# GpSimd instead of SyncE issues the late-stage loads into weight slots 1, 3, 5 and 7

## The chip, the cores and the metric

The kernel runs on the 8 cores of one Trainium2 chip. Every core computes 64 of the 512 positions, from a window that ends at its own positions. No core waits for another. The metric is the device time of the slowest core, in microseconds. Cores 0 to 3 are one die, cores 4 to 7 the other.

## The reference

One layer of a streaming encoder on x (1 x 512 x 2048), all float32:

```python
mod = silu(c) @ ada_w + ada_b                       # 2048 -> 6 * 2048
h = rms_norm(x, g1) * (1 + sc1) + sh1
z = h @ w_in + b_in                                 # x_rnn, g_rnn, x_pool, gates
ya = rg_lru(causal_dwconv(x_rnn)) * gelu(g_rnn)     # 8 heads of 256
yb = multiscale_pool(x_pool)
merged = gate_a * (ya @ proj_a) + gate_b * (yb @ proj_b)
x = x + gt1 * (merged @ w_out)
h = rms_norm(x, g2) * (1 + sc2) + sh2
up = causal_dwconv(h @ w_up)                        # 2 * 5632 wide
x = x + gt2 * ((silu(u_act) * u_lin) @ w_down)
return rms_norm(x, final_g)
```

All weights are read once by every core: 368 MB per core, against few positions. The recurrence needs the whole window, the rest only the core's own positions and a few before them.

## The kernel before, in words

All weights pass through one stream of 349 units, nearly all of 1 MiB (128 partitions of 2048 numbers). `stream()` writes the order of the units out: first the modulation weights (`ada`) and the recurrent branch (`x`, `g`), then, from unit 124 on, the **late stage** of 225 units: `gr` and `xp` (the gelu gate and the pooling branch), four rounds of `gb`, `ga`, `pb`, `pa`, then `wo`, then eleven groups `ua`, `ul` (up projection) with `dn` (down projection) of the group before behind them. The last fourteen units are `ua(10,2)`, `ua(10,3)`, four `ul(10,k)`, four `dn(9,k)`, four `dn(10,k)`.

A unit is loaded into a slot of `raw`. `slots()` gives each unit its slot: in the late stage the nine slots 0 to 8 in turn, whatever the unit is. `raw_at[key]` keeps the slot, how many loads the slot has had, and the unit that sat in it before (`before`). The first late unit, `gr(1,0)`, has slot 5, `gr(1,1)` slot 6, `gr(1,2)` slot 7, `gr(1,3)` slot 8, then `xp(0,0)` to `xp(0,3)` slots 0 to 3, `xp(1,0)` slot 4 and so on. The last five units, `dn(9,3)` and `dn(10,0)` to `dn(10,3)`, have slots 0 to 4.

SyncE (SP) issues every one of these loads, in the order of the stream (`load`, in `block.sync`): it waits until the unit before in that slot has been used (`used`: for the TensorE the semaphore `unit_done` or `pe_summed`, for the VectorE `mac`), then it issues the load, which adds 16 to the slot's semaphore `raw_in`. A wait holds all later loads back too, those into other slots among them.

Every unit but `ada`, `g` and `dn` then takes three steps, each engine in the order of the stream. ScalarE (ACT) rounds the unit to a high part (`w_hi`, L840). VectorE (DVE) subtracts it (`w_lo`, L1138), in the place of the raw data. TensorE (PE) multiplies 12 times (`three`, L568 to L570) and adds 1 to `unit_done`; only then is the slot free. A `dn` unit is multiplied as it is (`down`, L717), once `uf` of its group is made, which needs the last `ul` unit of that group.

GpSimd (POOL) sets a few constants at the start, waits for `h_lo_ready`, clears `z`, and then does nothing until the four `out_sb` multiplications at the end.

Of the kernel before, what the change touches and what calls it, by code (L numbers as in the profile page):

```python
# [46 lines left out]
HALF = AC // P  # L47


SLOTS = 13  # L50
LATE_HI = 9
G_SLOT = LATE_HI + 1
# [42 lines left out]
def on_pe(i, q):  # L95

    return q in (PE_EARLY if i < EARLY else PE_LATE)
# [7 lines left out]
def chunks():  # L105

    c = [("gr", 0), ("gr", 1), ("xp", 0), ("xp", 1), ("gr", 2), ("gr", 3)]
    for n in range(NQ):
        c += [("gb", n), ("ga", n), ("pb", n), ("pa", n)]
    c += [("wo", n) for n in range(NQ)]  # L110
    for g in range(GROUPS):
        c += [("ua", g), ("ul", g)]
        if g:
            c += [("dn", g - 1)]
    return c + [("dn", GROUPS - 1)]


def units_of(chunk):

    name, n = chunk  # L120
    own = [(name, n, k) for k in range(2 if name == "pb" else 4)]
    return [("pw", 0, 0)] + own if chunk == ("gb", 0) else own
# [10 lines left out]
def stream():  # L133


    s = []
    for i in range(EARLY):
        for q in range(AQ):
            s += [("ada", i, q)]
            if (i, q) in FIRST_HALVES:  # L140
                s += [FIRST_HALVES[i, q]]
    s += [("x", 0, 1)]
    for h in range(HEADS):
        ada = [("ada", i, q) for i, q in ada_of(h)]
        keys = period_keys(h)
        s += ada[:1] + keys[:1] + ada[1:3] + keys[1:2] + ada[3:5] + keys[2:3] + ada[5:] + keys[3:]
    for chunk in chunks()[1:]:
        s += units_of(chunk)
    return s


def slots():

    units = stream()
    late_from = units.index(units_of(chunks()[1])[0])
    heads_from = units.index(("ada", EARLY, 0))
    raw, hi, loads, last = {}, {}, [0] * SLOTS, {}  # L160
    turns = {"ada": 0, "x": 0, "late": 0, "hi": 0}

    def pick(ring, name):
        turns[name] += 1
        return ring[(turns[name] - 1) % len(ring)]

    for u, key in enumerate(units):
        late = u >= late_from
        if u == late_from:
            turns["late"], turns["hi"] = turns["ada"] % len(ADA_SLOTS), 0  # L170
        if key[0] == "g":
            slot = G_SLOT
        elif late:
            slot = pick(range(LATE_HI), "late")
        elif key[0] == "ada":
            slot = pick(ADA_SLOTS if u >= heads_from else ADA_SLOTS + (G_SLOT,), "ada")
        else:
            slot = pick(X_SLOTS, "x")
        loads[slot] += 1
        raw[key] = slot, loads[slot], last.get(slot)  # L180
        if key[0] == "g":
            hi[key] = slot, last.get(slot)
        last[slot] = key
        if key[0] not in ("ada", "g", "dn"):
            slot = pick(LATE_HI_ORDER if late else EARLY_HI, "hi")
            hi[key] = slot, last.get(slot)
            last[slot] = key
    return raw, hi
# [16 lines left out]
def build(nc):  # L205
    def dram(name, shape, kind="ExternalInput"):
        return nc.dram_tensor(name, shape, F32, kind=kind).ap()
# [7 lines left out]
    w_of = {  # L215
        "ada": dram("ada_w", [len(BLOCKS), AQ, P, UNIT]),
        "x": dram("w_x", [HEADS, 2, P, UNIT]),
        "g": dram("w_lru", [HEADS, 1, P, UNIT // 2]),
        "gr": dram("w_gr", [NQ, 4, P, UNIT]),
        "xp": dram("w_xp", [NQ // 2, 4, P, UNIT]),  # L220
        "pw": dram("w_pool", [1, 1, P, UNIT]),
        "ga": dram("w_ga", [NQ, 4, P, UNIT]),
        "gb": dram("w_gb", [NQ, 4, P, UNIT]),
# [10 lines left out]
    units = stream()  # L234
    raw_at, hi_at = slots()
# [11 lines left out]
    with ctx:  # L247
        def sem(name):
            return ctx.enter_context(nc.semaphore(name))
# [11 lines left out]
        raw, _ = at("raw", [P, LATE_HI + 2, UNIT], F32, 0)  # L261
        w_lo, _ = at("w_lo", [P, LATE_HI + 2, UNIT], F32R, 0)
        w_hi, o = at("w_hi", [P, SLOTS - LATE_HI, UNIT], F32R, 4 * UNIT * LATE_HI)


        h_hi, o2 = at("h_hi", [P, NT, WIN], F32R, o)
        hi_f, _ = at("hi_f", [P, NT, WIN], F32, o)
        h_lo, o3 = at("h_lo", [P, NT, WIN], F32R, o2)
        lo_f, _ = at("lo_f", [P, NT, WIN], F32, o2)
# [19 lines left out]
        rows, _ = at("rows", [P, 2, MC], F32, o3)  # L289
# [92 lines left out]
        def over(cols, n):  # L382

            return cols.unsqueeze(2).broadcast_to([P, cols.shape[1], n])
# [41 lines left out]
        def used(key):  # L426

            name, a, b = key
            if name == "ada":
                return (pe_summed, pe_units.index((a, b)) + 1) if on_pe(a, b) else (mac, macs_before(a, b + 1))  # L430
            return unit_done, w_at[key] + 1

        def loaded(key, j=0):

            return (last_half_in, 16) if j else (raw_in[raw_at[key][0]], 16 * raw_at[key][1])

        def split_of(key):

# [8 lines left out]
        def halves(key):  # L447

            n, parts = w_of[key[0]].shape[3], 2 if key == w_keys[-1] else 1
            return [slice(j * n // parts, (j + 1) * n // parts) for j in range(parts)]  # L450
# [6 lines left out]


        raw_in = [sem(f"raw_in{k}") for k in range(LATE_HI + 2)]
        last_half_in = sem("last_half_in")  # L460
        hi_made, lo_made, unit_done = sem("hi_made"), sem("lo_made"), sem("unit_done")
        params_in, consts_in, x_in = sem("params_in"), sem("consts_in"), [sem(f"x_in{q}") for q in range(NQ)]
# [33 lines left out]
        @block.sync  # L496
        def _(sp):
            def load(key):
                slot, _, before = raw_at[key]
                if before:  # L500
                    sp.wait_ge(*used(before))
                for j, half in enumerate(halves(key)):
                    sp.dma_start(raw[:, slot, half], w_of[key[0]][key[1], key[2], :, half]).then_inc(loaded(key, j)[0], 16)

            sp.dma_start(par[:], params).then_inc(params_in, 16)
            for q in range(NQ):
                qs = slice(q * QT, (q + 1) * QT)
                load(units[q])
                sp.dma_start(xT[:, qs], x_t[q]).then_inc(x_in[q], 16)
            sp.dma_start(const[:], consts).then_inc(consts_in, 16)  # L510
            for key in units[NQ:]:
                load(key)
                if key == ("gr", 2, 0):

                    sp.wait_ge(unit_done, w_at[("x", HEADS - 1, 1)] + 1)
                if key in (("gr", 3, 0), ("gr", 3, 2), ("gb", 0, 1), ("gb", 0, 3)):
                    n = (("gr", 3, 0), ("gr", 3, 2), ("gb", 0, 1), ("gb", 0, 3)).index(key)
                    sp.dma_start(gate_b_in[:, 4 * n:4 * n + 4], gate_bias[:, 4 * n:4 * n + 4]).then_inc(bias_in[n], 16)
                if key == ("gb", 0, 0):

                    sp.wait_ge(rec_kept, HEADS)
                    sp.dma_start(par_ffn[:], params_ffn).then_inc(ffn_in, 16)
                if key == ("gb", 1, 0):

                    sp.wait_ge(pooled_lo_made, len(WINDOWS))
                    sp.dma_start(x_own[:], x_own_t).then_inc(x_own_in, 16)
            for n in range(0, NQ, 2):
                sp.wait_ge(out_made, n + 1)
                sp.dma_start(out_t[:, n * QT:(n + 1) * QT], out_sb[:, n * QT:(n + 1) * QT]).then_inc(out_done, 16)
            sp.wait_ge(out_done, 16 * NQ)  # L530


        @block.gpsimd
        def _(pool):
            pool.memset(ones[:], 1.0).then_inc(const_ready, 1)
            pool.memset(token[:], 1.0).then_inc(token_set, 1)
            pool.memset(eps[:], EPS).then_inc(eps_set, 1)
            pool.memset(ident[:], 0.0).then_inc(const_ready, 1)
            pool.wait_ge(const_ready, 2)
            pool.affine_select(out=ident[:], in_=ident[:], compare_op=ALU.not_equal, fill=1.0, base=0,  # L540
                               pattern=[[-1, P]], channel_multiplier=1).then_inc(const_ready, 1)
            pool.wait_ge(const_ready, 3)
            pool.tensor_tensor(both[:], ident[:, 0:OWN], ident[:, OWN:], ALU.add).then_inc(const_ready, 1)


            pool.wait_ge(h_lo_ready, NT)
            pool.memset(z[:, :, 0:PAD], 0.0).then_inc(pads_ready, 1)

            for n in range(NQ):

                ts = slice(QT * n, QT * (n + 1))
                pool.wait_ge(x3_made, n + 1)
                pool.tensor_tensor(out_sb[:, ts], x2[:, ts, EXT - OWN:], over(col("g_out", QT * n, QT), OWN), ALU.mult
                                   ).then_inc(out_gained, 1)
# [1060 lines left out]
```

## Time and profile before

| | us |
|---|---|
| median of 3 runs (1117.1 to 1119.26) | 1117.11 |
| profiled execution: span of the slowest core (2) | 1127.6 |
| profiled execution: span of the fastest core (3) | 1121.6 |
| PE busy on core 2 | 979.2 |
| DVE busy on core 2 | 809.7 |
| ACT busy on core 2 | 597.9 |
| POOL busy on core 2 | 3.8 |

The profiled execution was timed by its spans alone: its slowest core took 1127.6 us, 10.5 us more than the median of the runs. The mean rate of the DMA queues over the span was 328 GB/s. The shares of the page are means over the whole span; the sections of the page are a table of busy tenths in 40 slices of 28.2 us each, the queues, the chain that ended last, the costliest groups of instructions, and the DMA issues with the median time from issue to landing.

### The profile page before, as it was taken

Reading aid. Unit: us, or ns where it says so; the run is one execution under the profiler, and the core shown is the slowest. Engines: PE = TensorE matmul, PEld = TensorE weight load, DVE = VectorE, ACT = ScalarE, POOL = GpSimd, SP = SyncE. Lnnn points to the kernel's source line nnn. Section 1 sums busy time; section 2 is a strip of 40 time slices with the busy share of each in tenths; the row PEclk is TensorE's granted clock in tenths of the full one; section 3 lists DMA queues with packets and bytes.
Section 4 is the critical chain, followed back from the end, with each engine's and each line's share of the span. In section 5 each row is a group of like instructions: output and inputs, shape, how many; then the busy total and the mean of one; then the engine's idle time right before and its main releaser. Section 6 shows DMA issues by size and latency. Waiting matters only on the chain.

```text
span 1127.6 us, 11058 instructions; the slowest of 8 cores (1121.6 to 1127.6 us)
## 1 busy us (share of the span) xinstructions
PE 979.2 (87%) x4312; PEld 571.0 (51%) x4312; DVE 809.7 (72%) x848; ACT 597.9 (53%) x542; POOL 3.8 (0%) x15
## 2 busy tenths in 40 slices
PE   4649689999999677999999989999898889888987
PEld 1106367777777344565555545554354335444553
DVE  2456388898898858987888877796667566656673
ACT  2132345656556658866666666674445433544452
POOL 0000000000000000000000000000000000000000
PEclk9758699999999898989999999999998889888989
DMA  9999999999999979999999999999999999999994
GB/s 287 334 337 336 334 336 284 338 333 339 336 333 330 333 259 331 331 331 334 339 340 337 337 339 336 339 338 331 337 347 333 336 343 338 336 339 342 330 336 174
DMA packets 53280, 369.38 MB, mean 328 GB/s; under 512 B 5836, under 2 KB 7788, under 8 KB 9196
## 3 DMA queue, kind: packets, MB, share of 16 engines
q1 hardware_dynamic: 52940, 368.41, 97.1%
q8 instruction: 34, 0.56, 0.2%
q10 hardware_dynamic: 288, 0.26, 0.1%
q14 instruction: 18, 0.15, 0.0%
HBM read 368.12 MB, written 0.52 MB: 327 GB/s over the span
## 4 chain that ended last, share of the span: by engine, by line
DMA 26%; PE 21%; DVE 8%; ACT 5%; issue 2%; DVEq 0%; ACTq 0%
DMA raw<-w_ua 15%; PE ps L568 7%; PE ps L570 6%; PE ps L569 6%; DVE w_lo L1138 6%; ACT w_hi L840 4%; DMA raw<-w_gb 4%; DMA raw<-w_wo 2%; DMA raw<-w_ga 2%; DMA raw<-w_pa 2%; DMA raw<-w_dn 2%; PE ps L717 1%; PE ps L733 0%; ACT L960 0%; PE ps L736 0%
## 5 line engine op out<-in xcount | busy, mean ns | idle before, releaser
L1138 DVE TENSOR_TENSOR w_lo<-raw,w_hi 128x2048 fp32r<-128x2048 f32 (+1 forms) x209 | 467.9, 2248 | 133.8 <-ACT w_hi L840 133.2
L840 ACT ACTIVATE w_hi<-raw 128x2048 fp32r<-128x2048 f32 (+1 forms) x209 | 391.7, 1881 | 254.9 <-DMA raw<-w_ua 92.7
L569 PE MATMUL ps<-w_hi,h_hi 128*67 128x512 f32 (+2 forms) x704 | 286.6, 407 | 0.0
L570 PE MATMUL ps<-w_lo,h_hi 128*67 128x512 f32 (+2 forms) x704 | 286.5, 407 | 0.0
L568 PE MATMUL ps<-w_hi,h_hi 128*67 128x512 f32 (+1 forms) x480 | 199.1, 415 | 52.9 <-DVE w_lo L1138 52.5
L1152 DVE SCALAR_TENSOR_TENSOR acc<-raw,cact,acc 128x1024 f32<-128x1024 f32 x92 | 118.0, 1283 | 63.8 <-DMA raw<-ada_w 62.1
L570 PEld LDWEIGHTS ps<-w_lo,h_hi 128*67 128x67 f32 (+2 forms) x704 | 100.8, 143 | 70.4 <-issue 9.2
L569 PEld LDWEIGHTS ps<-w_hi,h_hi 128*67 128x67 f32 (+2 forms) x704 | 101.4, 144 | 61.7 <-issue 7.3
L568 PEld LDWEIGHTS ps<-w_hi,h_hi 128*67 128x67 f32 (+1 forms) x480 | 68.8, 143 | 115.6 <-DVE w_lo L1138 72.9
L568 PE MATMUL ps<-w_hi,h_lo 128*66 128x512 f32 (+1 forms) x224 | 92.6, 413 | 24.0 <-DVE w_lo L1138 24.0
L574 PE MATMUL ps<-h_hi,w_lo 128*128 128x512 f32 x256 | 104.4, 408 | 7.9 <-DVE h_lo L1131 4.8
L575 PE MATMUL ps<-h_hi,w_hi 128*128 128x512 f32 x256 | 101.4, 396 | 0.0
L576 PE MATMUL ps<-h_lo,w_hi 128*128 128x512 f32 x256 | 101.3, 396 | 0.0
L593 PE MATMUL ps<-raw,cact 128*32 128x512 f32 x352 | 54.7, 708 | 31.6 <-DMA raw<-ada_w 27.4
L717 PE MATMUL ps<-raw,uf 128*64 128x512 f32 x352 | 80.8, 599 | 0.7 <-DMA raw<-w_dn 0.7
L574 PEld LDWEIGHTS ps<-h_hi,w_lo 128*128 128x128 f32 x256 | 49.1, 192 | 32.7 <-issue 12.6
L568 PEld LDWEIGHTS ps<-w_hi,h_lo 128*66 128x66 f32 (+1 forms) x224 | 32.1, 143 | 52.3 <-DVE w_lo L1138 30.7
L576 PEld LDWEIGHTS ps<-h_lo,w_hi 128*128 128x128 f32 x256 | 49.0, 192 | 10.8
L575 PEld LDWEIGHTS ps<-h_hi,w_hi 128*128 128x128 f32 x256 | 49.2, 192 | 9.6
L846 ACT ACTIVATE sums<-ps 128x512 f32<-128x512 f32 x12 | 7.1, 593 | 84.5 <-PE ps L601 84.5
L717 PEld LDWEIGHTS ps<-raw,uf 128*64 128x64 f32 x352 | 23.1, 136 | 44.0 <-issue 39.9
L593 PEld LDWEIGHTS ps<-raw,cact 128*32 128x32 f32 x352 | 8.0, 116 | 57.4 <-DMA raw<-ada_w 39.5
(166 smaller groups left out, 775.9 us busy)
## 6 DMA issues: line engine op xcount, KB each, us to landing
raw<-ada_w SPq DMA_DIRECT2D x96, 1024.0 KB, 19.6
raw<-w_ua SPq DMA_DIRECT2D x44, 1024.0 KB, 19.7
raw<-w_ul SPq DMA_DIRECT2D x44, 1024.0 KB, 21.2
raw<-w_dn SPq DMA_DIRECT2D x43, 1024.0 KB, 18.8
raw<-w_x SPq DMA_DIRECT2D x16, 1024.0 KB, 18.2
raw<-w_gr SPq DMA_DIRECT2D x16, 1024.0 KB, 13.5
raw<-w_gb SPq DMA_DIRECT2D x16, 1024.0 KB, 19.8
raw<-w_ga SPq DMA_DIRECT2D x16, 1024.0 KB, 20.1
```

Of the source, the lines that this page charges most:

```text
L568: pe.matmul(out, a_lo, b_hi, start=start, stop=False)
L569: pe.matmul(out, a_hi, b_hi, start=False, stop=False)
L570: return pe.matmul(out, a_hi, b_lo, start=False, stop=stop)
L574: pe.matmul(out, w_l, b_hi, start=start, stop=False)
L575: pe.matmul(out, w_h, b_hi, start=False, stop=False)
L576: return pe.matmul(out, w_h, b_lo, start=False, stop=stop)
L593: mm = pe.matmul(ps[j * TILE:(j + 1) * TILE, ada_bank(i)], small["cact"][:, t:t + 1].broadcast_to([P, TILE]), w[:, j * MC:(j + 1) * MC], s ...
L717: mm = pe.matmul(ps[half, DOWN_BANK + n], uf[:, g % 2, t], down_weights(key, t), start=g == 0 and t < 2, stop=g == GROUPS - 1 and t >= QT - 2)
L840: act.activation(hi, full, ACT.Copy).then_inc(hi_made, 1)
L846: act.activation(sums[:], ps[:, ada_bank(i)], ACT.Copy).then_inc(sums_kept, 1)
L1138: v.tensor_tensor(lo, full, hi.bitcast(F32), ALU.subtract).then_inc(lo_made, 1)
L1152: v.scalar_tensor_tensor(s, w, c, s, ALU.mult, ALU.add).then_inc(mac, 1)
```

## The change

100 of the 225 late loads, those whose slot is 1, 3, 5 or 7, are taken out of SP's program and put into GpSimd's, behind the clearing of `z`, in the same order and with the same waits for their own slot. Each of the four slots has a second semaphore for them, since a semaphore's count now has to follow the loads of one engine. Who consumes the units, and in what order, stays. The other 125 late loads and all the smaller ones stay on SP.

```diff
+LATE_POOL_SLOTS = (1, 3, 5, 7)
...
-        loads[slot] += 1
-        raw[key] = slot, loads[slot], last.get(slot)
+        n = by_pool if late and slot in LATE_POOL_SLOTS else loads
+        n[slot] += 1
+        raw[key] = slot, n[slot], last.get(slot), n is by_pool
...
-            return (last_half_in, 16) if j else (raw_in[raw_at[key][0]], 16 * raw_at[key][1])
+            slot, n, _, from_pool = raw_at[key]
+            return (last_half_in, 16) if j else (pool_raw_in[slot] if from_pool else raw_in[slot], 16 * n)
...
+        pool_raw_in = {k: sem(f"pool_raw_in{k}") for k in LATE_POOL_SLOTS}
...
             def load(key):
-                slot, _, before = raw_at[key]
+                slot, _, before, from_pool = raw_at[key]
+                if from_pool:
+                    return
...
+            for key in units:
+                slot, _, before, from_pool = raw_at[key]
+                if not from_pool:
+                    continue
+                if before:
+                    pool.wait_ge(*used(before))
+                for j, half in enumerate(halves(key)):
+                    pool.dma_start(raw[:, slot, half], w_of[key[0]][key[1], key[2], :, half]).then_inc(loaded(key, j)[0], 16)
```

**Where the late stage begins.** On SP the program before reads, from `gr(0,3)` on:

```order
L503 DMA raw<-w_gr 128x2048 [waits unit_done]
L503 DMA raw<-w_gr 128x2048 [waits mac]
L503 DMA raw<-w_gr 128x2048 [waits pe_summed]
L503 DMA raw<-w_gr 128x2048 [waits unit_done] x2
L503 DMA raw<-w_xp 128x2048 [waits mac]
L503 DMA raw<-w_xp 128x2048 [waits pe_summed]
L503 DMA raw<-w_xp 128x2048 [waits mac] x2
L503 DMA raw<-w_xp 128x2048 [waits pe_summed]
L503 DMA raw<-w_xp 128x2048 [waits unit_done] x3
```

These are `gr(0,3)`, `gr(1,0)`, `gr(1,1)`, then `gr(1,2)` and `gr(1,3)` (the x2), and the eight `xp` units. On SP the changed program reads, from `gr(0,3)` on:

```order
L509 DMA raw<-w_gr 128x2048 [waits unit_done]
L509 DMA raw<-w_gr 128x2048 [waits pe_summed]
L509 DMA raw<-w_gr 128x2048 [waits unit_done]
L509 DMA raw<-w_xp 128x2048 [waits mac] x2
L509 DMA raw<-w_xp 128x2048 [waits pe_summed]
```

These are `gr(0,3)`, `gr(1,1)`, `gr(1,3)`, then `xp(0,0)` and `xp(0,2)`, and `xp(1,0)`. On GpSimd the changed program reads, from the clearing of `z` on:

```order
L553 MEMSET z 128x2x3 [waits h_lo_ready]
L562 DMA raw<-w_gr 128x2048 [waits mac]
L562 DMA raw<-w_gr 128x2048 [waits unit_done]
L562 DMA raw<-w_xp 128x2048 [waits pe_summed]
L562 DMA raw<-w_xp 128x2048 [waits mac]
L562 DMA raw<-w_xp 128x2048 [waits unit_done] x2
```

These are, behind `z`, `gr(1,0)`, `gr(1,2)`, `xp(0,1)`, `xp(0,3)`, and `xp(1,1)` with `xp(1,3)`. What moved: `xp(0,1)` and `xp(0,3)` stand behind the wait of `gr(1,2)` alone, no longer behind that of `gr(1,3)` as well.

**Where it ends.** On SP the program before reads, from the units `ua(10,k)` on:

```order
L503 DMA raw<-w_ua 128x2048 [waits unit_done] x4
L503 DMA raw<-w_ul 128x2048 [waits unit_done] x4
L503 DMA raw<-w_dn 128x2048 [waits unit_done] x7
L503 DMA raw<-w_dn 128x1024 [waits unit_done]
L503 DMA raw<-w_dn 128x1024
L529 DMA out_t<-out_sb 128x256 [waits out_made] x2
```

The two rows of 1024 are the halves of `dn(10,3)`. On SP the changed program reads, from `ua(10,0)` and `ua(10,2)` on:

```order
L509 DMA raw<-w_ua 128x2048 [waits unit_done] x2
L509 DMA raw<-w_ul 128x2048 [waits unit_done] x2
L509 DMA raw<-w_dn 128x2048 [waits unit_done] x4
L509 DMA raw<-w_dn 128x1024 [waits unit_done]
L509 DMA raw<-w_dn 128x1024
L535 DMA out_t<-out_sb 128x256 [waits out_made] x2
```

Its `ul` units are `ul(10,0)` and `ul(10,2)`, its four whole `dn` units `dn(9,0)`, `dn(9,2)`, `dn(9,3)` and `dn(10,1)`. On GpSimd the changed program reads, from `ua(10,1)` and `ua(10,3)` on:

```order
L562 DMA raw<-w_ua 128x2048 [waits unit_done] x2
L562 DMA raw<-w_ul 128x2048 [waits unit_done] x2
L562 DMA raw<-w_dn 128x2048 [waits unit_done] x3
L568 TENSOR_TENSOR out_sb<-lo_f,par 128x256 [waits x3_made] x4
L249 UNCONDITIONAL_BRANCH
```

Its `ul` units are `ul(10,1)` and `ul(10,3)`, its `dn` units `dn(9,1)`, `dn(10,0)` and `dn(10,2)`. What moved: behind `ul(10,2)` SP had nine loads, and has five now; the other four are in the other queue.

## Rows read from the trace of the kernel before

**Rows 1.** The page: span, busy shares, DMA queue of SP
```profile
span 1127.6 us, 11058 instructions; the slowest of 8 cores (1121.6 to 1127.6 us)
...
GB/s 287 334 337 336 334 336 284 338 333 339 336 333 330 333 259 331 331 331 334 339 340 337 337 339 336 339 338 331 337 347 333 336 343 338 336 339 342 330 336 174
...
q1 hardware_dynamic: 52940, 368.41, 97.1%
```

**Rows 2.** Busy time by stretch: columns us, engines with counts, PEclk, DMA share, GB/s
```profile
400.00:420.00 20.00, 16.61 (x77) 8.32 (x77) 10.31 (x7) 12.20 (x14) 0.00 (x0) 0.91 0.68 224
440.00:460.00 20.00, 16.21 (x75) 10.16 (x74) 18.81 (x14) 16.61 (x20) 0.00 (x0) 1.00 1.00 338
600.00:700.00 100.00, 91.69 (x403) 51.60 (x402) 82.50 (x61) 63.71 (x43) 0.00 (x0) 1.00 1.00 336
```

**Rows 3.** Issues of L503 in 391:395, 402:405 and 410:412
```profile
L503 SPq DMA_DIRECT2D raw<-w_gr x1: 328/328/328, 393.7 to 393.7; - x1
...
L503 SPq DMA_DIRECT2D raw<-w_gr x1: 328/328/328, 403.9 to 403.9; - x1
...
L503 SPq DMA_DIRECT2D raw<-w_gr x1: 328/328/328, 411.7 to 411.7; - x1
...
DMA to landing us min/median/max: 6.1/6.1/6.1
```

**Rows 4.** The same 20 us on cores 1, 3 and 4
```profile
400.00:420.00 20.00, 16.35 (x75) 8.18 (x68) 11.77 (x8) 12.00 (x14) 0.00 (x0) 0.91 0.72 239
...
400.00:420.00 20.00, 14.05 (x71) 7.63 (x69) 8.87 (x6) 16.71 (x18) 0.00 (x0) 0.95 0.92 331
...
400.00:420.00 20.00, 16.15 (x83) 8.33 (x81) 10.24 (x7) 15.05 (x17) 0.00 (x0) 1.00 0.82 258
```

**Rows 5.** Spans and mean granted clock of cores 1 to 4
```profile
core 1: 1127.3 us, clock 0.929
core 2: 1127.6 us, clock 0.932
core 3: 1121.6 us, clock 0.939
core 4: 1126.0 us, clock 0.939
```

**Rows 6.** Issue to landing, L503 in 446:456 and in 600:700
```profile
DMA to landing us min/median/max: 11.5/12.1/12.7
...
DMA to landing us min/median/max: 18.3/20.3/21.8
```

**Rows 7.** ACT and PE in order of time, 1070 to 1122
```profile
1092.92 1.92 ACT L840 ACTIVATE w_hi<-raw 128x2048 fp32r<-128x2048 f32 x1 [0.96 <-DMA raw<-w_ul]
...
1100.32 1.94 PE L717 MATMUL ps<-raw,uf 128*64 128x512 f32 x8
...
1108.17 1.94 PE L717 MATMUL ps<-raw,uf 128*64 128x512 f32 x8 [0.22 <-DMA raw<-w_dn]
1110.62 1.94 PE L717 MATMUL ps<-raw,uf 128*64 128x512 f32 x8 [0.51 <-DMA raw<-w_dn]
...
1118.29 2.00 PE L733 MATMUL ps<-both,rows 128*128 128x64 f32 x16
```

**Rows 8.** Busy time by stretch at the end
```profile
1110.00:1112.00 2.00, 1.49 (x10) 0.48 (x8) 0.00 (x0) 0.60 (x1) 0.00 (x0) 1.00 0.60 242
1112.00:1114.00 2.00, 2.00 (x14) 1.17 (x12) 0.37 (x2) 0.60 (x1) 0.00 (x0) 1.00 0.18 74
```

**Rows 9.** The page: costliest groups: out<-in, count, busy us, mean ns, idle before
```profile
L1138 DVE TENSOR_TENSOR w_lo<-raw,w_hi 128x2048 fp32r<-128x2048 f32 (+1 forms) x209 | 467.9, 2248 | 133.8 <-ACT w_hi L840 133.2
L840 ACT ACTIVATE w_hi<-raw 128x2048 fp32r<-128x2048 f32 (+1 forms) x209 | 391.7, 1881 | 254.9 <-DMA raw<-w_ua 92.7
```

More of the change, by code:

```diff
@@ L159, in slots @@
     heads_from = units.index(("ada", EARLY, 0))
-    raw, hi, loads, last = {}, {}, [0] * SLOTS, {}
+    raw, hi, loads, by_pool, last = {}, {}, [0] * SLOTS, [0] * SLOTS, {}
     turns = {"ada": 0, "x": 0, "late": 0, "hi": 0}
```

## The prediction

> **What bounds the kernel.** I read the page first. Its queue section says that one queue, SP's, took 97.1% of the 16 DMA engines' time, and its row of GB/s stands at 330 to 347 in nearly every slice [rows 1]. The stretches say the same: in 600:700 the DMA share is 1.00 at 336 GB/s, while PE is busy 92% and DVE 83% [rows 2]. The costliest groups agree: ACT idles ahead of its rounding for loads, and DVE idles for ACT [rows 9]. So the kernel is a stream of bytes at the rate the memory gives, and a change to who issues the loads can act in three places only: where that stream has a hole, where the bytes are out but work is left, and in the rate itself.
>
> The reader should then look for the hole. The slice at 395 to 423 us moves 259 GB/s [rows 1], and the stretch 400:420 has a DMA share of 0.68 and 224 GB/s [rows 2]. It lies where the late stage begins. SP issued one load at 393.7, the next at 403.9 and the next at 411.7 [rows 3]. By the program's order the first is gr(1,1), the second gr(1,2), which waits for the unit before in slot 7, and the third gr(1,3), which waits for slot 8; four xp loads whose slots were free by then stood behind them. The load at 411.7 landed 6.1 us later, which is what a load takes with nothing ahead of it in the queue [rows 3]; in the steady stretch it takes 20.3 us [rows 6].
>
> The end is the second place. ACT takes up the last ul unit at 1092.92, as soon as it has landed, and PE begins the down products at 1100.32. From there to the last transposes at 1118.29 PE waits for loads only 0.22 and 0.51 us [rows 7]. The bytes run out at about 1111 (242 GB/s, then 74) [rows 8]. So the tail is a chain on PE as much as a wait for bytes: whatever makes the last ul units late by some time, makes the end late by that time.
>
> **The unit of account.** 1 MiB at 337 GB/s (the rate between 336 and 338 of [rows 2]) is 1.049/337 = 3.11 us.
>
> **Term 1, the hole.** GpSimd has its own queue of waits. At 403.9, when slot 7 is free, it issues gr(1,2) and at once xp(0,1) and xp(0,3), whose slots 1 and 3 held modulation units; SP meanwhile still stands at gr(1,3) until 411.7. Two loads more are then in the hole: 2 x 3.11 = 6.2 us of transfer. The hole of core 2 is 20 x (337 - 224)/337 = 6.7 us, so both fit. What is it worth to the slowest core? By [rows 4] the hole is 5.8 us on core 1, 0.4 on core 3 and 4.7 on core 4; taken off the spans of [rows 5] (on core 2 the 6.2 that can be filled), these become 1121.5, 1121.4, 1121.2 and 1121.3. That the spans fall together so well says that the hole is paid in full at the end, and that the slowest core would gain 1127.6 - 1121.5 = 6.1 us. Bounds: 0 if something else holds GpSimd, 6.7 if all is filled. The value is -6.1.
>
> Part is given back. A slot comes free only when PE has used its unit, and the loads moved forward are used no earlier. At 446:456 the time to landing is down to 11.5 [rows 6], against 6.1 with an empty queue: 5.4 us of queue is left there. Taking 6.1 out of it leaves the queues empty for 0.7 us. +0.7.
>
> **Term 2, the two queues.** Before, loads land in the order of use. With two queues on the same 16 engines they land in each queue's own order. No row shows two full queues side by side; the bounds are that the engines go by time of issue (nothing changes) and that one queue is drained ahead of the other. I take equal turns, the middle. GpSimd has 4/9 of the loads and gets half of the rate, so it runs ahead, SP's loads come later than now, and since the units are used in order, SP's are what all wait for. In the middle of the stage that costs nothing: the engines move the same bytes, and some 20.3/3.11 = 6 loads are under way, so neither stream of waits runs dry. It costs at the end. Behind ul(10,2), an SP load, nine loads stand now, in either queue or order. After the change five stand behind it in SP's queue, and of GpSimd's four between none (all sent by then) and four are left. With equal turns I count two: ul(10,2) lands when 7 loads are left, not 9, so 2 x 3.11 = 6.2 us nearer to the end of the bytes. Bounds 0 and 4 x 3.11 = 12.4. ul(10,3) follows it through ACT (1.9), DVE (2.2, [rows 9]) and PE as before. The down products hang on that, and are then bound by PE alone, so their 0.22 + 0.51 = 0.7 us of waiting goes. Term: +6.2 - 0.7 = +5.5.
>
> **Term 3, what issuing from GpSimd costs.** SP issues a load in 0.328 us [rows 3]. POOL is idle throughout the late stage, and a late issue by 1 or 2 us hides behind the 12 us or more that a load has until it lands [rows 6]; only the two in the hole are not covered. No row prices a load of GpSimd. The lower bound is 0, or less if a second queue keeps the engines fuller than share 1.00, which [rows 2] leaves no room for; the upper is 0.1 us of engine time per load, a third of an issue, for 100 loads: 10 us. The nearest row is the share of 1.00 at a rate the eight cores all have, which speaks for the memory as the limit and so for near 0. I take 0.01 us x 100 = +1.
>
> Here a rule stands against the change. In the row, DVE's subtraction of 2048 elements takes 2248 ns, 1.1 ns an element, 209 times [rows 9]. The Trainium skill, SBUF — State Buffer, section Who interferes with whom, says that transfers issued from GpSimd need it to write descriptors, and that VectorE in a two-port mode shuts GpSimd out for a whole instruction; it also says that tensor_tensor has no such mode. By the second sentence, the sum stays; if it did not hold, each issue could wait for one instruction, which is the fourth rival.
>
> **The sum.** -6.1 + 0.7 + 5.5 + 1 = +1.1 us on the profiled span of 1127.6. That span is 10.5 us over the median of 1117.11; I carry the difference over as it is, since hole and tail are not longer under the profiler by any row: 1117.1 + 1.1 = 1118.2.
>
> **Rivals.**
>
> B, the hole without the tail: the engines serve the two queues nearly by time of issue, or the tail has slack that I don't see. Then -6.1 + 0.7 + 1 - 0.7 = -5.1: 1112.0. For it: the full queue of 20.3 us gives the order time to even out. Against it: PE's tail is chained with 0.73 us of waiting in 18 [rows 7].
>
> C, slower, by unequal turns: one queue gets clearly less than the other at each engine. From a share of about 0.4 to 0.6 on, the units of the weaker queue come last throughout and four loads stand on the wrong side of ul(10,2): term 2 is 12.4 - 0.7 = 11.7, the sum +7.3: 1124.4. For it: nothing in the profile excludes it, as SP's queue had the engines to itself [rows 1]. Against it: nine slots in turn hold the faster queue to at most four loads ahead.
>
> D, slower, by a held GpSimd: each of its issues waits for a DVE instruction of 2.2 us. That costs 2.2 in the hole and 2.2 at the last GpSimd load before ul(10,3): +1.1 + 4.4 = +5.5: 1122.6.
>
> E, the hole isn't filled: GpSimd is itself held at 403.9, or the xp slots are not free. Then term 1 and its give-back go: 5.5 + 1 = +6.5: 1123.6. Against it: slots 1 and 3 held ada units whose last use PE and DVE had behind them by about 401.
>
> **Chances.** Forecast 0.40, B 0.25, C 0.18, D 0.09, E 0.08. A difference of 0.2% (2.2 us) is what a measurement tells from no change. The forecast's own spread puts 0.08 of its 0.40 below, 0.22 within and 0.10 above; B gives 0.23 below and 0.02 within; D 0.02 within and 0.07 above; C and E lie above. Faster 0.31, same 0.26, slower 0.43. The range reaches from B with a hole filled whole (1111.5) to C with some of term 3 (1127); that leaves out the upper part of term 3. The forecast's own range is 1114.5 to 1121.5.
>
> **What would show it.** Term 1: in 400:420 the rate of core 2 goes from 224 to over 300 GB/s, and two GpSimd issues of w_xp stand near 404. Its give-back: the share in 440:470 falls below 1.00. Term 2: to landing, GpSimd's loads take clearly less than SP's (some 9 against 20 us), and ACT's idle time for loads falls on units of SP. At the end, the time from the last bytes to the end of the span grows by about 5 us. Term 3: in 600:1100 the rate stays at 336 to 339; each 1% less is 7 us. If both queues land alike, term 2 is wrong and B holds; if the rate is under 334, term 3 is; if SP's loads take over 25 us, C.

## The result, and the profile after

The changed kernel took 1125.57 us in the median of 4 runs (1122.91 to 1128.46); the kernel before, run beside it, 1117.98 us (1117.1 to 1119.26). The ratio is 1.0065, with a 95% interval of 1.0051 to 1.0079: slower by 7.3 us. The forecast was +1.1 us, 1118.2 us. Some executions of any version run some per cent longer, with the cores of a die at a lower granted clock: the medians in us further down include them, ratios and mean core spans leave them out.

One caution before the rows are read. The profiled span after is shorter than the 1127.6 us of [rows 1], though the timed runs say the opposite. The profiled execution before was itself a long one: 10.5 us over its median. So below the kernel after is read against a second profile of the kernel before, taken in the first batch of experiments (its slowest core spans 1118.1 us). The page of the kernel after begins:

```profile
span 1122.2 us, 11058 instructions; the slowest of 8 cores (1114.6 to 1122.2 us)
...
GB/s 284 341 342 338 338 338 303 336 341 336 335 339 332 335 310 314 311 337 338 338 343 337 338 343 338 337 343 339 340 337 339 337 339 340 336 341 340 334 341 135
...
q1 hardware_dynamic: 38540, 263.55, 69.6%
q0 software_dynamic: 14400, 104.86, 27.3%
```

Two queues now carry what one did, 69.6 + 27.3 = 96.9% of the engines' time against 97.1% in [rows 1]. The slice that read 259 reads 310, but the two behind it, which read 331, now read 314 and 311. From the 18th slice on the rate is as before. The stretches of core 2 say the same, in the columns of [rows 2]:

```profile
400.00:420.00 20.00, 14.02 (x61) 7.50 (x60) 8.30 (x5) 14.08 (x16) 2.10 (x4) 0.82 0.89 304
420.00:440.00 20.00, 15.12 (x57) 9.24 (x58) 15.23 (x11) 17.34 (x17) 1.06 (x2) 0.75 0.93 308
440.00:470.00 30.00, 26.65 (x121) 16.36 (x120) 28.61 (x26) 25.70 (x30) 2.12 (x4) 1.00 0.94 313
600.00:700.00 100.00, 94.30 (x415) 55.25 (x413) 79.26 (x56) 62.32 (x44) 7.67 (x15) 0.97 1.00 339
```

The hole is filled (304 GB/s, against 224 in the first profile of the kernel before and 285 on this core in the second), and in 440:470 the share is below 1.00. GpSimd's instructions in order of time show who filled it:

```profile
373.24 0.72 POOL L562 DMA_DIRECT2D raw<-w_gr  x1 [225.88 <-DVE acc L1167]
400.32 0.54 POOL L562 DMA_DIRECT2D raw<-w_gr  x1 [26.36 <-PE ps L585]
400.85 1.04 POOL L562 DMA_DIRECT2D raw<-w_xp  x2
```

The last two rows are gr(1,2) and behind it xp(0,1) and xp(0,3), as the prediction had it. The first row, gr(1,0) at 373.24, is one that the prediction did not price. In the steady stretch 600:1000 of core 2 the landing times, with the ACT waits, are first for GpSimd's loads, then for SP's:

```profile
  ACT w_hi L855: 2.9, 3
...
DMA to landing us min/median/max: 10.6/12.5/16.2
```
```profile
  ACT w_hi L855: 100.8, 32
...
DMA to landing us min/median/max: 9.2/18.5/26.2
```

GpSimd's land in 12.5 us and SP's in 18.5, where one queue took 20.3 [rows 6]; of ACT's waits, 32 are for SP's loads and 3 for GpSimd's. That is what engines that take turns between the two queues would do.

### The profile page after: what moved, and what is told of

Its sections match the earlier page's. It is cut to its first block, busy times and chain, and to the rows that moved or that the text cites. A ratio compares the mean times of both kernels' runs of the same rounds, so it can differ in the third digit from the quotient of the medians.

```text
span 1122.2 us, 11058 instructions; the slowest of 8 cores (1114.6 to 1122.2 us)
## 1 busy us (share of the span) xinstructions
PE 979.4 (87%) x4312; PEld 573.6 (51%) x4312; DVE 804.7 (72%) x848; ACT 591.1 (53%) x542; POOL 56.9 (5%) x115
## 3 DMA queue, kind: packets, MB, share of 16 engines
q1 hardware_dynamic: 38540, 263.55, 69.6%
q0 software_dynamic: 14400, 104.86, 27.3%
## 4 chain that ended last, share of the span: by engine, by line
PE 29%; DMA 17%; DVE 10%; ACT 4%; issue 1%; DVEq 0%; ACTq 0%
DMA raw<-w_ua 9%; PE ps L583 9%; PE ps L584 8%; PE ps L585 8%; DVE w_lo L1153 8%; DMA raw<-w_ul 4%; ACT w_hi L855 4%; PE ps L732 2%; DMA raw<-w_gb 2%; DMA raw<-w_ga 2%; PE ps L751 0%; PE ps L748 0%; DVE lo_f L1341 0%; ACT L975 0%; DVE var L1251 0%
## 5 line engine op out<-in xcount | busy, mean ns | idle before, releaser
L1153 DVE TENSOR_TENSOR w_lo<-raw,w_hi 128x2048 fp32r<-128x2048 f32 (+1 forms) x209 | 463.2, 2246 | 119.1 <-ACT w_hi L855 118.5
L855 ACT ACTIVATE w_hi<-raw 128x2048 fp32r<-128x2048 f32 (+1 forms) x209 | 386.1, 1875 | 225.0 <-DMA raw<-w_ua 77.6
L1303 DVE TENSOR_TENSOR shift_b<-tap_sum,ps 128x4 f32<-128x4 f32 x22 | 3.4, 156 | 58.9 <-PE ps L751 58.9
```

What stands on the lines that cost most here:

```text
L855: act.activation(hi, full, ACT.Copy).then_inc(hi_made, 1)
L1153: v.tensor_tensor(lo, full, hi.bitcast(F32), ALU.subtract).then_inc(lo_made, 1)
```

## The experiments

The kernel before was timed again beside each batch: 1121.11, 1118.75 and 1126.01 us in the medians of batches 1 to 3. Since single cores scatter more than the effects, I also give for each kernel the mean of its eight core spans, as a difference to the kernel before of the same batch. The restricted versions all change one line of the changed kernel; after the first, its new form alone is shown. Each batch ran on a chip of its own.

**Batch 1: the start, the end, the rate.** First the kernel before, unedited, for a second profile.

> The kernel before, unchanged, profiled again. Theory A (the hole at 400:420 is smaller in most executions than in the profiled one, so that filling it is worth little, and what is left of the sum is the tail): the slowest core's span is near 1115 to 1118 instead of 1127.6, and the rate of its slowest cores in 400:420 is near 300 GB/s instead of 224. Theory B (the hole is always there and the loss of the change comes from elsewhere): span 1125 or more with a rate near 230 in 400:420. Ratio 1.000 by either.

Measured: ratio 0.9995 [0.9971, 1.002], the same. Each theory has one of its signs: the slowest core spans 1118.1 us, as A has it, and moves 236 GB/s in 400:420, as B has it; the others move 274 to 344.

The first 12 late units alone keep the change:

```diff
-        n = by_pool if late and slot in LATE_POOL_SLOTS else loads
+        n = by_pool if late and slot in LATE_POOL_SLOTS and u < late_from + 12 else loads
```

> GpSimd issues only the loads in slots 1, 3, 5 and 7 among the first 12 late units; all others are SP's. This is term 1 alone. If the hole is worth what the prediction said: 5 us faster, about 1112.5. Theory A: within 2 us of before, 1116 to 1119. A cost that lies in the start itself (queues shorter at 440:460): 2 us or more slower.

Measured: 1125.12 us, ratio 1.0022 [0.9991, 1.0053], mean core span +2.1 us. A gain of 5 us would be a ratio of 0.9955, well outside the interval. The loss itself is not clear of the noise in the ratio.

All but the last 27 units keep the change:

```diff
+        n = by_pool if late and slot in LATE_POOL_SLOTS and u < len(units) - 27 else loads
```

> GpSimd issues slots 1, 3, 5 and 7 as in the change, but the last 27 units are all SP's again, so that the last ul and dn units are loaded in the order of use. The tail theory (term 2 makes the loss): 1117 to 1119, that is back at before or better. The rate theory (each GpSimd load costs the stream some time): it keeps most of the loss, 88 of 100 loads being still GpSimd's, 1123 to 1125.

Measured: 1127.66 us, ratio 1.0038 [1.0008, 1.0069], mean core span +2.9 us: slower already without the end. Neither theory is met: the tail alone does not make the loss, and the middle adds only 0.8 us to the 2.1 of the start.

All late loads go to GpSimd:

```diff
-LATE_POOL_SLOTS = (1, 3, 5, 7)
+LATE_POOL_SLOTS = tuple(range(9))
```

> All 225 late loads are issued by GpSimd, in the order of the stream, so one queue holds them and nothing is out of order; SP keeps the few small loads. The rate theory: 225 loads at the cost of 100 in the change, so slower by 225/100 x 7 = 16 us, 1134, with a rate under 334 GB/s in 600:1000. The order theory: at before, 1117 to 1120.

Measured: 1127.14 us, ratio 1.0053 [1.003, 1.0076], mean core span +5.7 us. Core 1 reads in the start and in the steady stretch:

```profile
400.00:420.00 20.00, 10.59 (x39) 4.74 (x38) 9.03 (x5) 8.43 (x8) 3.66 (x7) 0.74 0.46 132
600.00:1000.00 400.00, 361.93 (x1560) 196.38 (x1559) 289.49 (x316) 216.21 (x148) 68.24 (x129) 0.94 1.00 340
```

GpSimd alone, with all eight cores streaming, moves 340 GB/s, so the theory of a lower rate falls. What is lost is lost at 400:420, where the hole is now deeper than before the change (132 GB/s, and 180 in the mean of the cores). The order theory (no change) is missed too, for one queue does not keep the old order: two loads, gr(1,0) and gr(1,1), are now ahead of SP loads that are used sooner. They landed at 386.1 and 400.8, gr(0,3) at 404.6 instead of 395.0, and PE waited 9.0 us for it instead of 2.0 (means of eight cores, against the second profile of the kernel before).

**Batch 2: which load at the start.** The traces of batch 1 pointed to gr(1,0), so it is taken alone, then left out alone; the end is taken alone as well.

```diff
+        n = by_pool if late and slot in LATE_POOL_SLOTS and u == late_from else loads
```

> GpSimd issues a single load, gr(1,0), the first of the late stage; the other 224 are SP's. Jump theory (on its own queue this load overtakes ada(11,4) to gr(0,3), which were issued before it and are used before it, and puts each of them off by one transfer of 3.1 us, on a stretch bound by a chain through them): gr(1,0) lands some 14 us earlier than before, gr(0,3) 3 us later, and the mean core span is 2 to 4 us longer. Theory that the start's loss comes from the xp loads that share the engines with gr(1,3): no change, within 1 us.

Measured: 1125.02 us, ratio 1.0041 [1.0014, 1.0069], mean core span +4.2 us. One load on another engine costs 4 us in this batch.

The start without it:

```diff
+        n = by_pool if late and slot in LATE_POOL_SLOTS and late_from < u < late_from + 12 else loads
```

> GpSimd issues the loads in slots 1, 3, 5 and 7 among the first 12 late units but gr(1,0), so the hole is filled and nothing overtakes ada and gr(0,k). If the hole is a loss of bytes that the end pays for (the prediction's term 1): 2 to 5 us faster than before in the mean core span. If the stretch 400:450 is bound by the chain of ACT, DVE and PE and the bytes moved forward are given back at 430:470: within 1 us of before.

Measured: 1123.37 us, ratio 1.0037 [1.0007, 1.0067], mean core span +2.3 us. The hole is filled here too, as core 1 shows (the kernel before, second profile, has 276 and 337 in its place, below):

```profile
400.00:420.00 20.00, 13.10 (x64) 7.34 (x65) 9.14 (x7) 15.92 (x18) 1.32 (x3) 0.84 0.91 295
430.00:470.00 40.00, 35.19 (x154) 21.95 (x154) 36.55 (x34) 33.70 (x38) 0.00 (x0) 0.96 0.94 318
```

Filling it gains nothing: what comes earlier in 400:420 is missing in 430:470. But neither expectation is met, as +2.3 us is more than "within 1 us". Part of it can be seen. GpSimd's xp(0,1) and xp(0,3) share the engines with SP's gr(1,3), so xp(0,0), which is used before them, landed at 421.0 instead of 412.0 in the mean. Core 1, its take-up by ACT in the kernel before (second profile), then here:

```profile
420.87 1.89 ACT L840 ACTIVATE w_hi<-raw 128x2048 fp32r<-128x2048 f32 x1
...
422.84 1.91 ACT L855 ACTIVATE w_hi<-raw 128x2048 fp32r<-128x2048 f32 x1 [2.11 <-DMA raw<-w_xp]
```

ACT waits 2.11 us for xp(0,0) on this core, 1.2 us in the mean, where it did not wait before.

The whole change without that one load:

```diff
+        n = by_pool if late and slot in LATE_POOL_SLOTS and u > late_from else loads
```

> The change, but gr(1,0) is issued by SP, so GpSimd has 99 loads and none before gr(0,2) is used. Jump theory: the mean core span falls by 2 to 4 us against the change, to 1116 to 1118, and what is left over before (1 to 3 us) is the end's order. Other theory: as the change, 1120.

Measured: 1133.56 us, ratio 1.0112 [1.0063, 1.0161], mean core span +7.1 us. A miss. I had expected the change without the jump to be level or faster. The parts add up in another way: start without gr(1,0) +2.3, end +5.1 (next), together 7.4 against 7.1 measured. But then gr(1,0) should add to this in the full change, and the full change was measured at 7.3 us on its own occasion, and in e2 the start with gr(1,0) at only +2.1. So gr(1,0) is shown to cost by itself; that its cost adds to the others is not shown, and the two comparisons that could show it speak against it (+2.1 with it and +2.3 without, 7.3 with it and +7.1 without). The cores of this run spread from 1114.7 to 1136.0 us in the profile, which limits what it can say.

The last 27 units alone:

```diff
+        n = by_pool if late and slot in LATE_POOL_SLOTS and u >= len(units) - 27 else loads
```

> GpSimd issues only slots 1, 3, 5 and 7 among the last 27 units. The prediction's term 2 alone: +5.5 us on every core. From the difference between the change and the run with all but the end: +2 us. The chain theory of the end: the last ul unit is ready some 2 us later with the bytes ending at the same time. No effect at the end: 0.

Measured: 1126.95 us, ratio 1.0071 [1.0044, 1.0098], mean core span +5.1 us; on cores whose mean granted clock was 0.925 or more, +2.8 us (1113.3 against 1110.5, medians). This is near the 5.5 us of term 2, but it is not the price of the end in the change, because this version has a seam of its own, where its second queue begins. Its first GpSimd loads, ua(9,1) and ua(9,3), pass a full SP queue, as gr(1,0) did: they landed at 1013.5 and 1019.7, and ua(9,0), used before them, at 1026.7 instead of 1019.0 (means). ACT waited 15.6 us for it instead of 6.3. In the change both queues have long been running there, and the wait is 6.4. Core 1, the take-up of ua(9,0), in the kernel before (second profile) and here:

```profile
1017.94 1.91 ACT L840 ACTIVATE w_hi<-raw 128x2048 fp32r<-128x2048 f32 x1 [4.44 <-DMA raw<-w_ua]
...
1026.16 3.71 ACT L855 ACTIVATE w_hi<-raw 128x2048 fp32r<-128x2048 f32 x2 [13.49 <-DMA raw<-w_ua]
```

How much of the 5.1 us is the seam's, no run tells.

**Batch 3: the middle, the mirror, the change once more.** On this chip cores 6 and 7 were longer than the others by more than 14 us in the profiled runs of all three versions, so I add the median span of cores 0 to 5. The ratios rest on only three executions of each version.

> The change itself, beside the others on one chip. If its parts add up (start with the jump of gr(1,0) +2 to +3, end +2.5, middle 0 to +1): mean core span 5 to 6 us over before, ratio 1.005 to 1.007.

Measured: 1148.81 us, ratio 1.012 [1.0049, 1.0191]; mean core span +9.8 us; cores 0 to 5 at 1125.4 against 1117.5 us, +7.9. The loss is there again, and it is larger than the sum of parts that I had expected (a ratio of 1.005 to 1.007).

The 83 loads of the middle alone:

```diff
+        n = by_pool if late and slot in LATE_POOL_SLOTS and late_from + 12 <= u < len(units) - 27 else loads
```

> GpSimd issues slots 1, 3, 5 and 7 for the units between the first 12 and the last 27 late ones, 83 loads. Order theory: the same bytes at the same rate in a stage where the queues never run dry, so mean core span within 1 us of before. Rate theory (each GpSimd load costs time): 83/100 of the change's loss, 4 to 5 us. A theory of uneven landing (SP's loads land late and PE's bursts lower its clock): 1 to 3 us and more on cores at a low clock.

Measured: 1136.05 us, ratio 1.0022 [0.9967, 1.0077]; mean core span +1.5 us; cores 0 to 5 at 1116.4, -1.1 us. The interval holds no change, but it also holds the 4 to 5 us of the rate theory; what speaks against that theory is the rate. Core 0 in the steady stretch:

```profile
600.00:1000.00 400.00, 354.06 (x1545) 190.99 (x1544) 284.58 (x309) 211.51 (x148) 30.16 (x57) 0.97 0.99 337
```

Overtaking in the middle of a full stream costs nothing that these runs can measure.

The mirror, with the even slots on GpSimd:

```diff
-LATE_POOL_SLOTS = (1, 3, 5, 7)
+LATE_POOL_SLOTS = (0, 2, 4, 6, 8)
```

> GpSimd issues slots 0, 2, 4, 6 and 8 instead, 5 of 9 loads, and SP the odd ones. gr(1,0) is then SP's and overtakes nothing, but the two queues are as mixed as in the change. If the engines take the queues in equal turns, times to landing are mirrored: about 20 us for GpSimd's loads and 12 for SP's. If they favour GpSimd's queue, its loads land in 16 us or less and SP's in as much. Mean core span: jump theory 2 to 4 us over before, less than the change; a cost of GpSimd's issue: more than the change.

Measured: 1143.07 us, ratio 1.0101 [1.0047, 1.0154]; mean core span +9.3 us; cores 0 to 5 at 1124.4, +6.9 us. That is about the loss of the change on this chip (+9.8 and +7.9), and not the 2 to 4 us that I had expected. In 600:1000 of core 0 the ACT waits and landing times are, first for GpSimd's (now five slots of nine), then for SP's:

```profile
  ACT w_hi L855: 68.6, 22
...
DMA to landing us min/median/max: 6.5/13.4/23.6
```
```profile
  ACT w_hi L855: 0.7, 2
...
DMA to landing us min/median/max: 5.5/11.0/14.9
```

Now GpSimd's come later and SP's first. So neither kind of queue is favoured: the queue with more loads is the late one, as equal turns would have it. The gap is smaller than in the change, and not the 20 against 12 that I had expected. I had expected that nothing is overtaken at the start here, and that was wrong too: gr(1,1), now GpSimd's first, was issued at 385.4 and landed at 397.2 (means of cores 0 to 5), and put off gr(0,3) from 394.2 to 397.0.

## Why the prediction was right or wrong

**What was right.** The bound, and with luck the likeliest sign (slower): the sum came out at +1.1 only because a gain of 5.4 us at the start, which is not there, was set against a tail of 5.5. The measured 1125.57 lies outside the forecast's own 1114.5 to 1121.5; the rivals nearest to it, C (1124.4) and E (1123.6), are near by number alone, as neither mechanism was seen. The stream keeps its rate whoever issues, 339 and 340 GB/s. Term 3 cannot be told from nil (between e2 and e3 the middle adds 0.8 us): GpSimd takes 0.527 us for an issue where SP takes 0.328, and that is hidden. Rival D, a GpSimd held by DVE, has no trace of it: in the steady stretch, with DVE busy 79%, an issue took 0.527 us and at most 0.544, and the hole was filled. Rival E falls by the same rows. Term 2's mechanism, equal turns, is borne out, and C's unequal ones did not come (18.5 us to landing, not over 25; the mirror swaps them).

Of the turns, the trace showed 12.5 against 18.5 us, swapped in the mirror. The Trainium skill, DMA: Bandwidth & Descriptors, section Queues, rings and completion order, has each engine take turns between its queue rows, packet by packet. By that rule the trace agrees.

**Term 1 was wrong, in its price and in what it left out.** It had the hole filled, which happened, and held that the hole is paid in full at the end of the kernel. The evidence was that spans less holes fell together over four cores [rows 4, 5]. The failed step is the conclusion "that the hole is paid in full at the end". Filling it without gr(1,0) gained nothing (+2.3 us, where about -5 was due). The agreement of hole and span is found again: in the second profile of the kernel before, too, core 0 has the shallowest hole and nearly the shortest span (1111.9 us), and core 6 the deepest hole and the longest span (1118.1 us):

```profile
400.00:420.00 20.00, 13.87 (x64) 7.81 (x64) 9.13 (x6) 17.00 (x19) 0.00 (x0) 0.83 0.98 344
...
400.00:420.00 20.00, 11.91 (x62) 6.44 (x60) 8.40 (x4) 16.70 (x18) 0.00 (x0) 0.96 0.75 236
```

But PE's first matmul of gr(0,3) on these two cores is at

```profile
397.09 0.45 PE L568 MATMUL ps<-w_hi,h_lo 128*66 128x512 f32 x1 [1.37 <-DVE w_lo L1138]
...
403.08 0.45 PE L568 MATMUL ps<-w_hi,h_lo 128*66 128x512 f32 x1 [2.80 <-DVE w_lo L1138]
```

Core 6 is 6.0 us behind before its hole begins, and ends 6.2 us behind. A core that comes late to the last recurrence frees its slots late, and would so have both the hole and the late end: two effects of one lateness, which I had taken for cause and effect. This fits these two cores, and in part core 3, which is 2.8 us behind core 0 at this matmul and ends 4.1 us behind; no run tests it.

What the runs showed in its place: the hole lies beside a chain that ends later than the bytes. From 395 to 415 us PE, ACT and DVE work off the last recurrence; loads cannot be used before it is through. The xp units landed at 407.4 and 410.3 instead of 415.1 and 421.8 (means over the cores), and ACT took them up 4.6 us later than before. The bytes moved forward were missing in 430:470, because a slot comes free only when its unit has been used. The prediction put what is given back at 0.7 us; it was all of it. Core 1 of the kernel before (second profile):

```profile
400.00:420.00 20.00, 13.87 (x62) 7.56 (x61) 8.19 (x6) 14.87 (x18) 0.00 (x0) 0.76 0.83 276
430.00:470.00 40.00, 35.86 (x164) 22.25 (x163) 37.24 (x39) 32.53 (x37) 0.00 (x0) 1.00 1.00 337
```

and the kernel after:

```profile
400.00:420.00 20.00, 13.59 (x60) 7.39 (x60) 6.97 (x4) 14.50 (x17) 0.53 (x1) 0.76 0.97 327
430.00:470.00 40.00, 35.85 (x163) 22.30 (x162) 36.58 (x33) 34.18 (x38) 2.65 (x5) 1.00 0.98 303
```

20 x (327 - 276) = 1020 KB came earlier, and 40 x (337 - 303) = 1360 KB were missing later. In the mean of the eight cores the rate goes from 294 to 320 GB/s in 400:420, from 338 to 306 in 420:440 and from 330 to 312 in 440:470: 520 KB come earlier and 1180 KB are missing later, so the stream is 660 KB or 2.0 us behind, near the +2.1 of e2.

**The step that was not there: gr(1,0) jumps the queue.** SP issued it at 372.0 behind seven loads that are used before it, ada(11,3) to ada(11,7), gr(0,2) and gr(0,3), and it landed at 398.1. From GpSimd it was issued at 371.4 and landed at 383.4, in 12 us instead of 26 (means over the cores; in e5 it was 369.9 and 382.0). Its first neighbour, ada(11,3), was landing already and kept its time (376.0 after 376.2). Each of the six behind it came one transfer later, by the prediction's own unit 3.11 us: gr(0,2) at 385.6 after 382.6, ada(11,7) at 394.9 after 391.9, gr(0,3) at 397.7 after 395.0. ACT and PE wait for them. ACT and PE in order of time on core 1 show what it does, first in the kernel before (second profile; start, duration, instruction, idle time ahead and its end):

```profile
395.14 1.92 ACT L840 ACTIVATE w_hi<-raw 128x2048 fp32r<-128x2048 f32 x1 [7.35 <-DMA raw<-w_gr]
...
399.44 0.45 PE L568 MATMUL ps<-w_hi,h_lo 128*66 128x512 f32 x1 [2.05 <-DVE w_lo L1138]
...
403.92 1.06 PE L593 MATMUL ps<-raw,cact 128*32 128x512 f32 x8
...
405.88 0.60 ACT L846 ACTIVATE sums<-ps 128x512 f32<-128x512 f32 x1 [2.79 <-PE ps L601]
...
414.47 3.69 ACT L840 ACTIVATE w_hi<-raw 128x2048 fp32r<-128x2048 f32 x2
```

then after:

```profile
397.08 5.51 ACT L855 ACTIVATE w_hi<-raw 128x2048 fp32r<-128x2048 f32 x3 [10.48 <-DMA raw<-w_gr]
...
401.37 0.69 PE L583 MATMUL ps<-w_hi,h_lo 128*66 128x512 f32 x1 [5.34 <-DVE w_lo L1153]
...
406.28 1.06 PE L608 MATMUL ps<-raw,cact 128*32 128x512 f32 x8
...
408.24 0.60 ACT L861 ACTIVATE sums<-ps 128x512 f32<-128x512 f32 x1 [5.44 <-PE ps L616]
...
416.83 3.69 ACT L855 ACTIVATE w_hi<-raw 128x2048 fp32r<-128x2048 f32 x2
```

and with gr(1,0) alone moved (e5), where the same is seen:

```profile
397.79 5.51 ACT L855 ACTIVATE w_hi<-raw 128x2048 fp32r<-128x2048 f32 x3 [9.95 <-DMA raw<-w_gr]
...
402.08 0.69 PE L583 MATMUL ps<-w_hi,h_lo 128*66 128x512 f32 x1 [5.11 <-DVE w_lo L1153]
...
416.91 1.89 ACT L855 ACTIVATE w_hi<-raw 128x2048 fp32r<-128x2048 f32 x1
```

The reader is to see two things. PE waits 5.34 us for gr(0,3) instead of 2.05. And the first matmul takes 0.69 us instead of 0.45: the granted clock is at its lower level, 0.50 in 400:404 on this core, which is 1.2 GHz. The means of eight cores:

| | PE waits for gr(0,3), us | first 12 matmuls, to the next job, us | cores that begin slowed |
| --- | --- | --- | --- |
| before, second profile | 2.0 | 3.3 | 0 |
| after | 4.8 | 5.0 | 8 |
| e5, gr(1,0) alone | 4.8 | 4.9 | 7 |
| e8, start without it | 1.7 | 3.3 | 0 |

The wait costs 2.8 us and the lower clock behind it 1.7 more: 4.5 us. ACT takes up gr(1,2) at 417.7 in the mean after, 413.1 before: 4.6 us later, as the sum has it, and 413.8 in e8. The mean core span of e5 is 4.2 us longer. So the delay at the start is shown, by the load alone and by its absence. What it costs at the end of the kernel is less sure. In e5's trace ACT's take-ups fall 4.4 us behind the second profile between gr(0,3) and gr(1,2), and only 1.8 of that is left at the last ul unit; and with other loads moved too, taking gr(1,0) out gave nothing back (e8 beside e2, e6 beside the change).

**Term 2 was right in kind and, by the trace of the change, over-sized.** From the landing of the last load, the second half of dn(10,3), to the end of the span it was 11.8 us before (second profile) and 14.9 after, in the mean of the cores: +3.1. The prediction had +5.5. Bytes and PE at the end on core 2, after, in the columns of [rows 8] and [rows 7]:

```profile
1102.00:1104.00 2.00, 2.00 (x12) 0.66 (x10) 0.00 (x0) 0.00 (x0) 0.00 (x0) 1.00 0.67 266
1104.00:1106.00 2.00, 2.00 (x12) 0.64 (x10) 0.00 (x0) 0.52 (x1) 0.00 (x0) 1.00 0.12 47
```
```profile
1096.03 1.94 PE L732 MATMUL ps<-raw,uf 128*64 128x512 f32 x8
1097.89 0.47 PE L751 MATMUL ps<-ident,rows 67*128 67x67 f32 x4
1098.29 8.80 PE L732 MATMUL ps<-raw,uf 128*64 128x512 f32 x40
...
1112.83 2.00 PE L748 MATMUL ps<-both,rows 128*128 128x64 f32 x16
```

As foretold, PE no longer waits for a dn load on this core; on two of the eight, 3 and 7, it still waits 1.0 and 1.6 us. The mis-sized factor is the count of loads on the wrong side of ul(10,2). When it lands, three of GpSimd's four are still to come on every core, not two. It lands 22.3 us ahead of the last bytes instead of 27.3 (means), so 5.0 us nearer, where the prediction had 6.2. And ul(10,3) has landed before it now and is rounded right behind it, so ACT's last take-up is only 4.3 us nearer to the last bytes (19.9 against 24.2). From that take-up to the end it is 34.8 us instead of 35.9, which leaves 3.1.

**What is left open.** The start costs 2.1 us (e2), the middle 0.8, which is within the noise (e3 less e2), the end 3.1 by the traces: 6.0 against the 7.3 measured. That sum mixes batches, mean core spans and single traces, so it is an account and no proof, and the same change cost 9.8 us of mean core span in batch 3. The loss goes with the granted clock (in e7 +2.8 on cores at 0.925 or more, +4.7 on those under 0.91, 1119.5 against 1114.8), but no run set the clock apart. Open too is the rest of the 2.3 us of e8, beyond the 1.2 that ACT waits for xp(0,0), and why e2 shows less than e5. A fixed cost of 1 to 2 us for having any load at all on GpSimd is excluded by no run either.

## What to carry to other kernels

A queue is also an order. Before a load is moved to a second queue, ask what was ahead of it in the first: it will land after its own queue's loads alone, and what it passes, if used sooner, comes later by one transfer. The place to look is where the second queue begins: its first loads pass all that the first queue still holds, here gr(1,0) at the start and ua(9,1) in the run with the end alone. An experiment that switches the second queue on for one stage alone adds such a place, and its time is not the price of that stage. A hole in the bytes is worth filling only if someone can use them at once; look at what the consumers wait for inside the hole, and before a hole is taken for the cause of a core's late end, see whether that core was already late ahead of it. Here overtaking in the middle of a full stream, once both queues ran, cost nothing measurable; at both ends of it it cost.

## What was not expected of the hardware

A wait of PE grown by 2.8 us cost 1.7 us more, since the granted clock was at 1.2 GHz when PE began again, on all eight cores after and on none before. The length of the wait alone does not say it: on core 2 before (second profile) PE had waited 3.96 us and its first matmul took 0.44 us; on core 6 after it had waited 3.84 and the first took 0.69. GpSimd alone sustains 340 GB/s with 1 MiB loads at 0.527 us an issue (0.72 the first one), no less than SP with 0.328. And a load in a queue of its own beside a full one landed in 12 us (gr(1,0), 371.4 to 383.4), where the same load in the full queue took 26.
